# Decode attention behind the K and V steps, q earlier, f multiplied into B, the recurrence on VectorE

## The chip, the cores and the metric

The kernel runs on all 8 cores of one Trainium2 chip. Each core has five engines that run their own instruction streams beside each other: TensorE (PE; matmuls), VectorE (DVE), ScalarE (ACT), GpSimd (POOL) and SyncE (SP, which here issues transfers). They wait for one another by semaphores. Transfers between HBM and the on-chip memory are done by 16 DMA engines a core; most are issued by SP, and some, the gathers of cache pages above all, by GpSimd. The metric is the device time of the slowest core in microseconds (us), lower is better.

## What is computed

One inference step of one layer, in float32. A prompt of 512 positions and 8 sequences with 4 new tokens each pass through it. The weights `w_in` give u, q, k, v, the forget gates and two sigmoid gates:

```python
z = rms_norm(x, norm_g) @ w_in
u, q, k, v, f_logit, gate_ssm, gate_att = jnp.split(z, SPLIT_POINTS, axis=-1)
# S5 branch, 64 groups of 16 channels, 64 complex states each
e = abar - 1;  f = e / a;  bbar = f[..., None] * b          # complex
h[t] = abar * h[t - 1] + bbar @ u[t]
y = gelu(Re(c @ h) + d * u);  y_ssm = y * sigmoid(y @ w_glu + b_glu)
# attention with forget gates: causal for the prompt; for a new token over
# 16 cached pages of 128 rows (found by a page table) and the new rows
s = q @ k.T * scale + decay;  y_att = softmax(s) @ v
merged = sigmoid(gate_ssm) * (y_ssm @ w_br_ssm) + sigmoid(gate_att) * (y_att @ w_br_att)
x = x + merged @ w_out
x = x + (silu(xn @ w_ffn_gate) * (xn @ w_ffn_up)) @ w_ffn_down
```

The lines on S5 and on attention are shortened from the reference. Outputs are the new x, k, v, the forget gates' logarithms and the last S5 states.

## The kernel before

Each core owns 64 prompt positions and one sequence's 4 new tokens, 68 positions (`OWN`). What attention and the state at the core's first position need of the other prompt positions it computes itself: u, k and v for all 516 positions, the window. Everything else is for its 68 own positions.

All large weights stream through in 464 units of 512 KB (`w_raw`, 128x1024 float32). ScalarE copies a unit into `w_hi` (L426), a shorter format, VectorE subtracts that from the unit and puts the rest in its place as `w_lo` (L434), and TensorE multiplies hi by hi, hi by lo and lo by hi. SP issues the transfers in the order of the units; a unit waits for its slot of `w_raw`, and ScalarE for a slot of `w_hi`. A unit of the window takes 48 matmuls (L458, `window_product`), the others ("small") six matmuls of 512 columns (L444 to L448, `product`).

There is no scheduler. Each engine's stream is written out by hand, step by step, and constants at the top of the file say which piece stands behind which step. The stages are:

- the window, steps m = 0 to 47, two steps to a tile: u in tiles 0 to 7, k in 8 to 15, v in 16 to 23. Behind some steps stand small units: the 16 units of q behind m = 33 to 37 (`Q_STEPS`), 24 of the 64 gate units behind m = 39 to 46 (`G_STEPS`). The S5 set-up, the k norms (square root on ScalarE, a reciprocal L1845 and a product L1846 on VectorE) and the turns of V (L1201) lie between these.
- the rest: 40 gate units, counted by k, with prompt attention for the heads in pairs (scores L1325, values L1344), 16 pages of K (`decode_scores`, L1361) and the sums y over the states (L1383) between them; 8 GLU units with the decode probabilities and first values; 16 units of the SSM branch (`ys`) with the other pages of V (L1443); 16 of the attention branch, 32 of the output projection, 176 of the FFN (w_gate, w_up), and 88 of w_down.

A page of K or V is one gather of 512 KB, issued by GpSimd (L813) into a ring of 4 buffers for K and 6 for V. GpSimd issues in order, and the gathers stand at the end of its stream. Ahead of them are the S5 set-up, the multiplication of BU by f (L786 to L791, 6 operations for each of 8 tiles) and the recurrence, `next_state`: 68 positions of three dependent operations, a product of 128x128 (L767), a sum (L769) and a sum into `hs` (L770), both 128x64. The decode scores get their decay from a matmul at the head of each group of four pages (the seed, L1356), which takes `decay_4` that VectorE spreads (L1883). `c_q` (L1288, L1290, at `CQ_STEP` 40) puts the query's own cumulated decay on the score rows; `cum_s` and `cum_p` (L1807, L1812) are its inputs.

The raw ring has 4 slots in the late window, 6 behind the first q step and 10 in the rest (`RAW_SLOTS`, `RAW_PHASES`).

Of the kernel before, what the change touches and what calls it, by code (L numbers as in the profile page):

```python
# [15 lines left out]
F32 = mybir.dt.float32  # L16
# [6 lines left out]
P = 128  # L23
# [30 lines left out]
Q_STEPS, G_STEPS = (33, 34, 35, 36, 37), tuple(range(39, 47))  # L54
# [43 lines left out]
RAW_SLOTS = (0, 1, 2, 3, 4, 5, 6, 7), (0, 1, 2, 3), (1, 2, 3, 0, 8, 9), (2, 3, 0, 8, 9, 10, 11, 12, 13, 1)  # L98
# [3 lines left out]
RAW_PHASES = u_win(HS_STEP), u_win(Q_STEPS[0]), U_REST  # L102
# [7 lines left out]
Q_TURN_STEP = 38  # L110
LF_STEP = 5
TOT_STEP, LATER_STEP = 19, 24
B_STEP, C_STEP = 22, 29
BU_STEP = 25
Z_COL = 300
CQ_STEP = 40
Y_STEP = 30
PAIR_STEP, PAIR_EACH = 4, 9
DEC_STEP = 5
NEW_STEP = 38  # L120
PROB_STEP = 2
# [30 lines left out]
def page_ring():  # L152

    slot = [i % K_RING for i in range(N_PAGES)] + [i % V_RING for i in range(N_PAGES)]
    before = [max((j for j in range(i) if slot[j] == slot[i]), default=None) for i in range(2 * N_PAGES)]
    return slot, before, [slot[:i + 1].count(slot[i]) for i in range(2 * N_PAGES)]
# [15 lines left out]
def build(nc, a):  # L172
# [10 lines left out]
    class Area:  # L183
# [78 lines left out]
    decay = in_s("decay", [P, PAGE])  # L262
    tot_past = in_s("tot_past", [P, 2])
# [46 lines left out]
    bu_sb = at("bu_sb", [P, 2, 2, 4, OWN], F32, o_v1)  # L310
    bu_im = at("bu_im", [P, 2, 4, OWN], F32, o_v1 + 2 * 2 * 4 * OWN * 4)
# [11 lines left out]
    decay_4 = in_x("decay_4", [P, 4, PAGE])  # L323
    page = [in_x(f"page{i}", [P, HEADS * P]) for i in range(2)]
    in_x = Area(o_past_ring, o_a)
    scores = in_x("scores", [ROWS, N_PAGES * PAGE])
    page += [in_x(f"page{i}", [P, HEADS * P]) for i in range(2, K_RING)]
    page += [at(f"page{i}", [P, HEADS * P], F32, o_v + (i - K_RING) * HEADS * P * 4) for i in range(K_RING, V_RING)]
# [5 lines left out]
    prob_d = at("prob_d", [P, N_PAGES, ROWS], F32, o_v + 8192)  # L334
# [40 lines left out]
        + [o_u, o_u + SLOT] + [o_ring_x + i * SLOT for i in range(4)]  # L375
# [4 lines left out]
    over_b, in_window = raw_at[8:10], raw_at[10:] + hi_at[4:]  # L380
# [3 lines left out]

    page_slot, page_before, page_times = page_ring()
# [189 lines left out]
    s_cq, s_cqc = sem("c_q_spread"), sem("c_q_copied")  # L575
# [13 lines left out]
    s_npt, s_drec = sem("new_prob_copied"), sem("decode_sum_inverse")  # L589
# [15 lines left out]
    with nc.Block() as block:  # L605

        @block.sync
        def _(sp):
# [14 lines left out]
            for m in range(2, N_WIN * UW):  # L623
# [39 lines left out]
        def _(pool):  # L663
# [117 lines left out]
            for t in range(KH):  # L781
                pool.wait_ge(s_buc, t + 1)
                rows = slice(4 * t, 4 * t + 4)
                fr, fi = (f_fac[:, c, rows].unsqueeze(2).broadcast_to([P, 4, OWN]) for c in range(2))
                b_re, b_im = bu_sb[:, t % 2, 0, :, :], bu_sb[:, t % 2, 1, :, :]
                step.also(pool.tensor_tensor(hs[:, 0, rows, :], b_re, fr, ALU.mult))  # L786
                step.also(pool.tensor_tensor(hs[:, 1, rows, :], b_re, fi, ALU.mult))
                step.also(pool.tensor_tensor(bu_im[:, 0, :, :], b_im, fi, ALU.mult))
                step(pool, pool.tensor_tensor(bu_im[:, 1, :, :], b_im, fr, ALU.mult))
                step.also(pool.tensor_tensor(hs[:, 0, rows, :], hs[:, 0, rows, :], bu_im[:, 0, :, :], ALU.subtract))  # L790
                step(pool, pool.tensor_tensor(hs[:, 1, rows, :], hs[:, 1, rows, :], bu_im[:, 1, :, :], ALU.add))  # L791
                pool.sem_inc(s_hin, 1)

            pool.wait_ge(s_const, 80)
# [4 lines left out]
            for x, t in [(h_0[:, :, :], OWN_P)] + [(hs[:, :, :, t - 1], t) for t in range(OWN_P + 1, OWN)]:  # L799
                next_state(x, t)  # L800
# [1348 lines left out]
```

## Time and profile before

| | |
|---|---|
| median of the runs shown | 1091.51 us (1089.66 to 1091.85) |
| profiled execution | 1100.29 us; span 1098.1 us on core 1 |
| spans of the 8 cores | 1089.4 to 1098.1 us |
| mean granted TensorE clock | 0.981 to 0.986 of full speed |
| busy of the span | PE 93%, DVE 71%, ACT 55%, POOL 29% |
| HBM read | 268.40 MB, 245 GB/s over the span |
| first gate unit of the rest, first GLU unit, first SSM branch unit | 420.8, 535.3, 559.7 us |

The profile records one execution on its slowest core. The span is the time from the first to the last instruction of that core; the execution's own time lies 2.2 us above it. An engine's busy share is an average over stages with different limits, so the stages are read one by one: which wait ends last in each. Busy TensorE counts matmuls that are pipelined, so that groups of it overlap.

### The profile page before, as it was taken

The numbers are of one execution on the slowest core, as the hardware profiler recorded it, in microseconds if no ns is written. First come the engines' busy times: TensorE is split into PE (matmuls) and PEld (weight loads), VectorE is DVE, ScalarE is ACT, GpSimd is POOL, SyncE is SP. The second block draws the span as 40 slices with busy tenths as digits, with TensorE's granted clock in tenths as the row PEclk, the third lists the DMA queues.
The fourth block names the chain that finished last, engine by engine and source line by source line (L and its number), as shares of the span: only waits on it lengthen the run. The fifth ranks groups of instructions, "written<-read, shape, count | busy, mean of one in ns | idle before, by whom it ended". The sixth has DMA issues, their size and how long they took to land.

```text
span 1098.1 us, 15987 instructions; the slowest of 8 cores (1089.4 to 1098.1 us)
## 1 busy us (share of the span) xinstructions
PE 1023.7 (93%) x6196; PEld 693.9 (63%) x6196; DVE 781.4 (71%) x993; ACT 606.6 (55%) x737; POOL 314.3 (29%) x513
## 2 busy tenths in 40 slices
PE   5899999999989998799888998999999999999998
PEld 4799999999868885445554554544544444444443
DVE  5977778655765547376665987887877778777776
ACT  5513343323443436355764777776766666666665
POOL 2684440465998888221140000000000000000000
PEclk9989999999999999799899999999999999999999
DMA  8412140323764559999999999999999999999996
GB/s 271 155 61 78 59 134 22 88 78 110 219 194 155 185 203 276 260 314 292 302 294 325 319 325 334 323 331 325 330 331 322 335 320 338 324 324 334 323 334 215
DMA packets 75451, 270.63 MB, mean 246 GB/s; under 512 B 10140, under 2 KB 10308, under 8 KB 74540
## 3 DMA queue, kind: packets, MB, share of 16 engines
q1 hardware_dynamic: 68976, 251.12, 70.6%
q0 software_dynamic: 5248, 18.22, 5.7%
q8 instruction: 49, 0.80, 0.3%
q10 hardware_dynamic: 1152, 0.28, 0.1%
q14 instruction: 26, 0.21, 0.1%
HBM read 268.40 MB, written 1.18 MB: 245 GB/s over the span
## 4 chain that ended last, share of the span: by engine, by line
PE 37%; DMA 31%; POOL 14%; DVE 9%; ACT 5%; issue 4%; SPq 0%; POOLq 0%; ACTq 0%; DVEq 0%
DMA w_raw<-w_up 17%; PE ps L458 15%; DMA w_raw<-w_down 8%; PE ps L448 6%; DVE w_lo L434 6%; POOL h_prod L767 5%; PE ps L444 5%; PE ps L445 4%; POOL h_t L769 4%; POOL hs L770 4%; ACT w_hi L426 3%; DMA x_raw<-x_t 2%; DMA page<-cache_v,idx 2%; PE ps L1175 1%; DMA w_raw<-w_out 1%
## 5 line engine op out<-in xcount | busy, mean ns | idle before, releaser
L434 DVE TENSOR_TENSOR w_lo<-w_raw,w_hi 128x1024 fp32r<-128x1024 f32 x464 | 570.6, 1237 | 274.4 <-ACT w_hi L426 268.4
L426 ACT ACTIVATE w_hi<-w_raw 128x1024 fp32r<-128x1024 f32 x464 | 489.3, 1059 | 442.2 <-PE ps L458 133.5
L458 PE MATMUL ps<-xn_hi,w_hi 128*128 128x258 f32 x768 | 163.4, 295 | 2.9 <-DVE stage L1731 2.9
L458 PE MATMUL ps<-xn_lo,w_hi 128*128 128x258 f32 x768 | 158.3, 288 | 0.0
L444 PE MATMUL ps<-w_hi,x_hi 128*68 128x512 f32 x352 | 140.5, 399 | 5.0 <-ACT w_hi L426 4.4
L445 PE MATMUL ps<-w_hi,x_lo 128*68 128x512 f32 x352 | 138.4, 393 | 0.0
L458 PEld LDWEIGHTS ps<-xn_hi,w_hi 128*128 128x128 f32 x768 | 123.5, 195 | 6.7 <-DVE stage L1731 3.1
L458 PEld LDWEIGHTS ps<-xn_lo,w_hi 128*128 128x128 f32 x768 | 122.4, 195 | 0.2
L448 PE MATMUL ps<-w_lo,x_hi 128*68 128x512 f32 x352 | 115.9, 410 | 6.4 <-DVE w_lo L434 1.4
L458 PE MATMUL ps<-xn_hi,w_lo 128*128 128x258 f32 x768 | 100.9, 284 | 0.0
L458 PEld LDWEIGHTS ps<-xn_hi,w_lo 128*128 128x128 f32 x768 | 96.4, 190 | 0.4 <-issue 0.4
L448 PEld LDWEIGHTS ps<-w_lo,x_hi 128*68 128x68 f32 x352 | 39.6, 138 | 67.5 <-DVE w_lo L434 58.2
L444 PEld LDWEIGHTS ps<-w_hi,x_hi 128*68 128x68 f32 x352 | 48.5, 138 | 51.1 <-ACT w_hi L426 19.1
L444 PE MATMUL ps<-w_hi,h_hi 128*68 128x512 f32 x176 | 70.3, 399 | 1.1 <-ACT w_hi L426 1.0
L445 PE MATMUL ps<-w_hi,h_lo 128*68 128x512 f32 x176 | 69.2, 393 | 0.0
L445 PEld LDWEIGHTS ps<-w_hi,x_lo 128*68 128x68 f32 x352 | 48.6, 138 | 26.4
L448 PE MATMUL ps<-w_lo,h_hi 128*68 128x512 f32 x176 | 58.4, 413 | 3.0
L767 POOL TENSOR_TENSOR h_prod<-hs,coef 128x128 f32<-128x128 f32 x66 | 50.2, 761 | 5.2
L769 POOL TENSOR_TENSOR h_t<-h_prod 128x64 f32<-128x64 f32 x68 | 43.5, 640 | 5.3
L448 PEld LDWEIGHTS ps<-w_lo,h_hi 128*68 128x68 f32 x176 | 18.9, 138 | 35.5 <-DVE w_lo L434 32.4
L770 POOL TENSOR_TENSOR hs<-h_t,hs 128x64 f32<-128x64 f32 x68 | 38.8, 570 | 5.3
L444 PEld LDWEIGHTS ps<-w_hi,h_hi 128*68 128x68 f32 x176 | 24.2, 138 | 25.4 <-ACT w_hi L426 9.1
(392 smaller groups left out, 1273.2 us busy)
## 6 DMA issues: line engine op xcount, KB each, us to landing
w_raw<-w_up SPq DMA_DIRECT2D x176, 512.0 KB, 12.7
w_raw<-w_down SPq DMA_DIRECT2D x88, 512.0 KB, 12.8
w_raw<-w_gate SPq DMA_DIRECT2D x64, 512.0 KB, 6.2
w_raw<-w_kvu SPq DMA_DIRECT2D x48, 512.0 KB, 5.2
w_raw<-w_out SPq DMA_DIRECT2D x32, 512.0 KB, 8.4
w_raw<-w_q SPq DMA_DIRECT2D x16, 512.0 KB, 5.0
w_raw<-w_br_ssm SPq DMA_DIRECT2D x16, 512.0 KB, 8.6
w_raw<-w_br_att SPq DMA_DIRECT2D x16, 512.0 KB, 6.4
```

What stands on the lines that cost most here:

```text
L426: act.activation(w_hi[hi_slot[n]][:, :], w_raw[s][:, :], ACT.Copy).then_inc(s_hi, 1)
L434: eng.tensor_tensor(w_lo[s][:, :], w_raw[s][:, :], w_hi[hi_slot[n]][:, :].bitcast(F32), ALU.subtract)\
L444: pe.matmul(out, hi(KU * j + kt), whi[:, cols], start=j == 0 and kt == 0, stop=False)
L445: pe.matmul(out, lo(KU * j + kt), whi[:, cols], start=False, stop=False)
L448: mm = pe.matmul(out, hi(KU * j + kt), wlo[:, kt * NT:(kt + 1) * NT], start=False, stop=j == units - 1 and kt == KU - 1)
L458: mm = pe.matmul(ps[:, bank + half, 0:HT], w[:, kt * P:(kt + 1) * P], x[:, s * KW + kt, half * HT:(half + 1) * HT], start=first, stop=last ...
L767: step(pool, pool.tensor_tensor(h_prod[:, :, :, :], x.unsqueeze(1).broadcast_to([P, 2, 2, STILES]), coef[:, :, :, :], ALU.mult))
L769: step(pool, pool.tensor_tensor(h_t[:, :, :], h_prod[:, :, 0, :], h_prod[:, :, 1, :], ALU.add))
L770: step(pool, pool.tensor_tensor(hs[:, :, :, t], h_t[:, :, :], hs[:, :, :, t], ALU.add))
L1175: mm = pe.matmul(ps[:, 5, m * 16 * BLOCKS:(m + 1) * 16 * BLOCKS], pw_nat[:, w % 2, s, g, :, :].rearrange("p c n -> p (c n)"), u_nat[:, w / ...
```

## The change

- q stands behind steps 24 to 28, and its turn at 29. No gate stands in the window: all 64 gate units are in the rest.
- The recurrence goes from GpSimd to VectorE, five positions behind each step from 33 to 46 (`H_STEP`, `H_EACH`).
- The pages of K stand behind steps 33 to 38 (3, 3, 3, 3, 2, 2), new scores behind 38, exponentials 39, the turns of the probabilities 40 and 41, the pages of V behind 42 to 47 (3, 3, 3, 3, 2, 2). One ring of 4 buffers serves both. `c_q` goes from step 40 to 34.
- f is turned (step 19), spread over the channels by 64 matmuls with a 32-column stationary (steps 20 and 21) and multiplied into B by VectorE (`times_f`, twice six operations of 512 columns). BU then goes from its bank into `hs` by ScalarE, and GpSimd's 48 operations go.
- GpSimd gathers right behind the S5 set-up. c_t (1 MB) is loaded by GpSimd once all pages are used; x_own once y is summed.
- Raw slots: six from step 24 to 33, ten others in the rest, two of them free only when the pages are used. The k sums use other banks, at even steps.
- Prompt attention starts at k = 5 (was 4) with 12 units to a pair of heads (was 9). The new token's values stand at k = 5, the turn of the decode rows at k = 8.

Cut to its core, the diff is:

```diff
-Q_STEPS, G_STEPS = (33, 34, 35, 36, 37), tuple(range(39, 47))
+Q_STEPS, G_STEPS = (24, 25, 26, 27, 28), ()
-RAW_SLOTS = (0, 1, 2, 3, 4, 5, 6, 7), (0, 1, 2, 3), (1, 2, 3, 0, 8, 9), (2, 3, 0, 8, 9, 10, 11, 12, 13, 1)
+RAW_SLOTS = (0, 1, 2, 3, 4, 5, 6, 7), (0, 1, 2, 3, 14, 15), (1, 2, 3, 0), (0, 1, 2, 10, 11, 12, 13, 8, 9, 3)
-PAIR_STEP, PAIR_EACH = 4, 9
+PAIR_STEP, PAIR_EACH = 5, 12
+H_STEP, H_EACH = 33, 5
+K_STEPS = {33: range(0, 3), 34: range(3, 6), 35: range(6, 9), 36: range(9, 12), 37: range(12, 14), 38: range(14, 16)}
+NEW_STEP, EXP_STEP, PROB_STEP = 38, 39, 40
+V_STEPS = {42: range(0, 3), 43: range(3, 6), 44: range(6, 9), 45: range(9, 12), 46: range(12, 14), 47: range(14, 16)}
-K_RING, V_RING = 4, 6
+RING = 4
...
# GpSimd
-            for x, t in [(h_0[:, :, :], OWN_P)] + [(hs[:, :, :, t - 1], t) for t in range(OWN_P + 1, OWN)]:
-                next_state(x, t)
...
+            gather(0)
+            gather(1)
+            pool.wait_ge(s_bu, KH)
+            for i in range(2, N_PAGES):
+                gather(i)
...
+            pool.wait_ge(s_pgu, 2 * N_PAGES)
+            pool.dma_start(c_t[:, :, :, :], a["c_t"]).then_inc(s_lfp, 16)
...
# VectorE
+            def times_f(half):
+
+                eng.wait_ge(s_disc, 32)
+                eng.wait_ge(s_ff, half + 1)
...
+                dve.also(eng.tensor_tensor(fb_tmp[:, 0, :, :], b_im, f_im, ALU.mult))
+                dve(eng, eng.tensor_tensor(fb_tmp[:, 1, :, :], b_re, f_im, ALU.mult))
+                dve.also(eng.tensor_tensor(b_re, b_re, f_re, ALU.mult))
+                dve(eng, eng.tensor_tensor(b_im, b_im, f_re, ALU.mult))
+                dve.also(eng.tensor_tensor(b_re, b_re, fb_tmp[:, 0, :, :], ALU.subtract))
+                dve(eng, eng.tensor_tensor(b_im, b_im, fb_tmp[:, 1, :, :], ALU.add))
+                eng.sem_inc(s_bbar, 1)
+            def next_state(x, t):
+
+                dve(eng, eng.tensor_tensor(h_prod[:, :, :, :], x.unsqueeze(1).broadcast_to([P, 2, 2, STILES]),
+                                           coef[:, :, :, :], ALU.mult))
+                dve(eng, eng.tensor_tensor(h_t[:, :, :], h_prod[:, :, 0, :], h_prod[:, :, 1, :], ALU.add))
+                dve(eng, eng.tensor_tensor(hs[:, :, :, t], h_t[:, :, :], hs[:, :, :, t], ALU.add))
...
+                if m >= H_STEP:
+                    for x, t in positions[H_EACH * (m - H_STEP):H_EACH * (m - H_STEP + 1)]:
+                        next_state(x, t)
...
# TensorE
+            def spread_f(half):
+
+                pe.wait_ge(s_ftc, 1)
+                if half:
+                    pe.wait_ge(s_bbar, 1)
...
+            def decode_scores(p):
+
+                gr, b = divmod(p, 4)
+                bank = 4 + gr % 2
+                if b == 0:
+
+                    pe.wait_ge(*((s_dev, gr - 1) if gr >= 2 else (s_hin, KH)))
+                    pe.wait_ge(s_d4, gr + 1)
...
+                pe.wait_ge(s_page[p % RING], 16 * (p // RING + 1))
...
+                for p in K_STEPS.get(m, ()):
+                    decode_scores(p)
...
+                for p in V_STEPS.get(m, ()):
+                    decode_values(p)
```

How the order moves is shown at three places. TensorE behind step 35 of the window in the kernel before (the row with w_lo of 258 columns ends the step's window product; the rows behind it are q units):

```order
L458 MATMUL ps<-xn_hi,w_lo_190 128x258 x16
L444 MATMUL ps<-w_hi_203,xn_hi 68x512
L445 MATMUL ps<-w_hi_203,xn_lo 68x512
L444 MATMUL ps<-w_hi_203,xn_hi 68x512
L445 MATMUL ps<-w_hi_203,xn_lo 68x512
L448 MATMUL ps<-w_lo_187,xn_hi 68x512 x2
```

and TensorE behind step 34 of the changed one:

```order
L454 MATMUL ps<-xn_hi,w_lo_189 128x258 x16
L1333 MATMUL ps<-ones,cum_p 128x2 x4
L1335 MATMUL ps<-ones,cum_s 128x2
L1210 MATMUL ps<-page_138,qz 32x128 x8
L1205 MATMUL ps<-decay_91,sel_row 128x512
L1210 MATMUL ps<-page_135,qz 32x128 x8
L1210 MATMUL ps<-page_136,qz 32x128 x8
L454 MATMUL ps<-xn_hi,w_hi_206 128x258 x2
```

Where units of q stood, three pages stand now, and c_q ahead of them. VectorE around c_q in the kernel before, at step 39 (w_lo rows are the split of weight units):

```order
L434 TENSOR_TENSOR w_lo_196<-w_raw_182,w_hi_203 128x1024
L1802 MEMSET qz 128x256
L1804 COPY qz<-q_t 128x4x4 x2
L1807 TENSOR_TENSOR cum_s<-sel_s,cum 8x128
L1812 TENSOR_TENSOR cum_p<-sel_p,cum 8x512
L1719 COPY v_nat<-ps 128x4x128
```

and in the changed one, from the fifth position of step 33 to the first of step 34:

```order
L1733 TENSOR_TENSOR h_prod<-h_run,coef 128x128
L1735 TENSOR_TENSOR h_t<-h_prod 128x64
L1736 TENSOR_TENSOR hs<-h_t,hs 128x64
L1741 TENSOR_TENSOR decay_91<-decay,page_of 128x512
L1907 RECIPROCAL k_root<-k_root 128x516
L1908 SCALAR_TENSOR_TENSOR k_t<-k_t,vecs,k_root 128x516
L430 TENSOR_TENSOR w_lo_189<-w_raw_173,w_hi_205 128x1024
L1827 TENSOR_TENSOR cum_s<-sel_s,cum 8x128
L1833 TENSOR_TENSOR cum_p<-sel_p,cum 8x512
L1733 TENSOR_TENSOR h_prod<-hs,coef 128x128
```

Five positions, the last K tile's norm and the spread of the decay stand ahead of c_q's inputs now. GpSimd from the last position of the recurrence to the gathers, before:

```order
L767 TENSOR_TENSOR h_prod<-hs,coef 128x128
L769 TENSOR_TENSOR h_t<-h_prod 128x64
L770 TENSOR_TENSOR hs<-h_t,hs 128x64
L805 TENSOR_SCALAR c_t<-c_t 128x32x32
L807 DMA k_out<-k_t 1024x1x68
L817 COPY st_own<-hs 128x64
L818 COPY st_own<-hs 128x64
L820 DMA st_out<-st_own 128x128
L813 DMA page_134<-cache_k,idx 128x1024
```

and from the end of the S5 set-up in the changed one:

```order
L753 TENSOR_TENSOR h_run<-h_prod 128x32
L766 COPY coef<-a_bar 128x32
L767 COPY coef<-a_bar 128x32
L768 COPY coef<-a_bar 128x32
L769 TENSOR_SCALAR coef<-a_bar 128x32
L776 DMA page_135<-cache_k,idx 128x1024
L776 DMA page_136<-cache_k,idx 128x1024
```

No recurrence stands ahead of the first gather any more.

## Rows read from the trace of the kernel before

The page gives engine times; TensorE is PE, its weight loads PEld.

**Rows 1.** The chain that ended last (part 4 of the page): shares by engine and by line.

```profile
PE 37%; DMA 31%; POOL 14%; DVE 9%; ACT 5%; issue 4%; SPq 0%; POOLq 0%; ACTq 0%; DVEq 0%
DMA w_raw<-w_up 17%; PE ps L458 15%; DMA w_raw<-w_down 8%; PE ps L448 6%; DVE w_lo L434 6%; POOL h_prod L767 5%; PE ps L444 5%; PE ps L445 4%; POOL h_t L769 4%; POOL hs L770 4%; ACT w_hi L426 3%; DMA x_raw<-x_t 2%; DMA page<-cache_v,idx 2%; PE ps L1175 1%; DMA w_raw<-w_out 1%
```

**Rows 2.** Stretches of the span: start:end, us; busy by engine; PEclk, DMA share, GB/s.

```profile
440.00:460.00 20.00, 12.64 (x87) 7.24 (x87) 5.41 (x7) 6.42 (x7) 4.10 (x4) 0.67 0.97 250
...
535.00:560.00 25.00, 19.07 (x141) 12.15 (x140) 13.15 (x19) 21.30 (x33) 3.48 (x4) 0.86 0.95 286
...
670.00:820.00 150.00, 143.08 (x584) 72.47 (x585) 119.97 (x113) 107.53 (x115) 0.00 (x0) 1.00 1.00 329
```

**Rows 3.** ScalarE's weight copies in 460:560 and 680:1080: busy, mean ns, idle before, releasers.

```profile
L426 ACT ACTIVATE w_hi<-w_raw 128x1024 fp32r<-128x1024 f32 x38 | 39.5, 1053 | 34.6 <-PE ps L448 34.6
...
L426 ACT ACTIVATE w_hi<-w_raw 128x1024 fp32r<-128x1024 f32 x251 | 265.5, 1060 | 123.4 <-DMA w_raw<-w_up 75.8 <-DMA w_raw<-w_down 39.0 <-PE ps L448 8.1
```

**Rows 4.** The chain in order of time: start us, us, what.

```profile
178.36 5.87 PE ps L458 x48
...
259.58 5.83 PE ps L458 x48
...
436.17 11.14 DMA page<-cache_k,idx
...
573.16 17.18 DMA page<-cache_v,idx
...
1087.86 1.24 DVE w_lo L434
```

**Rows 5.** First use by TensorE of tiles xo_hi, y_hi, ys_hi: ns min/median/max, first, last start.

```profile
L444 PE MATMUL ps<-w_hi,xo_hi x80: 387/397/696, 420.8 to 534.3; 128*68 128x512 f32 x80
...
L444 PE MATMUL ps<-w_hi,y_hi x16: 388/392/774, 535.3 to 554.9; 128*68 128x512 f32 x16
...
L444 PE MATMUL ps<-w_hi,ys_hi x32: 390/400/477, 559.7 to 596.7; 128*68 128x512 f32 x32
```

**Rows 6.** TensorE in order of time, 271 to 277: start us, us, instruction.

```profile
271.95 0.40 PE L444 MATMUL ps<-w_hi,xn_hi 128*68 128x512 f32 x1
...
273.35 0.39 PE L444 MATMUL ps<-w_hi,xn_hi 128*68 128x512 f32 x1
...
276.14 1.03 PE L1309 MATMUL ps<-stage,ones 128*128 128x258 f32 x4
```

**Rows 7.** TensorE groups: busy us, mean ns, idle before and releaser.

```profile
L1361 PE MATMUL ps<-page,qz 128*32 128x128 f32 x256 | 10.7, 288 | 12.8 <-DMA page<-cache_k,idx 12.8
...
L1254 PE MATMUL ps<-ident,q_nat 68*128 68x68 f32 x8 | 0.7, 234 | 4.6 <-DVEq L1754 4.6
```

**Rows 8.** VectorE groups, shapes apart.

```profile
L1845 DVE RECIPROCAL k_root<-k_root 128x516 f32<-128x516 f32 x8 | 27.0, 3377 | 5.6 <-ACT k_root L981 5.1
...
L1883 DVE TENSOR_TENSOR decay<-decay,page_of 128x512 f32<-128x512 f32 x4 | 2.8, 709 | 0.0
...
L521 DVE TENSOR_TENSOR pw<-pw_e 128x128 f32<-128x128 f32 x4 | 1.3, 336 | 0.1
...
L521 DVE TENSOR_TENSOR pw<-pw_e 128x64 f32<-128x64 f32 x4 | 0.9, 225 | 0.1
```

**Rows 9.** VectorE in order of time, 183 to 200.

```profile
187.35 0.75 DVE L1709 TENSOR_REDUCE w_sum<-w_prod 128x16 f32<-128x256 f32 x2
```

**Rows 10.** GpSimd: the tile hs, and the gathers of K pages.

```profile
L770 POOL TENSOR_TENSOR hs<-h_t,hs x68: 354/362/1425, 280.8 to 427.9; 128x64 f32<-128x64 f32 x68
...
L813 POOL DMA_INDIRECT page<-cache_k,idx x16 | 16.8, 1053 | 53.2 <-PE ps L1361 52.1 <-issue 1.1
```

**Rows 11.** DMA issues (part 6 of the page): count, KB each, us to landing.

```profile
w_raw<-w_up SPq DMA_DIRECT2D x176, 512.0 KB, 12.7
...
w_raw<-w_gate SPq DMA_DIRECT2D x64, 512.0 KB, 6.2
w_raw<-w_kvu SPq DMA_DIRECT2D x48, 512.0 KB, 5.2
```

More of the change, by code:

```diff
@@ L149, in units_ahead, with step_of @@
     return ahead[0], ahead[1:]
[L152 to L156, printed above, removed]
+def step_of(page):
+    return next(m for m, pages in K_STEPS.items() if page in pages)
 def two_pi_parts():
@@ L322, in build @@
     prob_t = in_x("prob_t", [P, SEQ // P, P])
[L323 to L328, printed above, removed]
+    scores = at("scores", [ROWS, N_PAGES * PAGE], F32, o_v1)
+    page = [at(f"page{i}", [P, HEADS * P], F32, o) for i, o in enumerate((o_u + 2 * SLOT, o_u + 3 * SLOT, o_w, o_w + SLOT))]
     mask_p = at("mask_p", [P, SEQ], F32, o_bs)
@@ L1015, in _ @@
                .then_inc(s_yah, 1)
+            act.wait_ge(s_otr, 1)
+            for g in range(2):
+                act.activation(ya_hi[:, 4 * g:4 * g + 4, OWN_P:OWN], decode_out(g), ACT.Copy).then_inc(s_yah, 1)
             def glu_gate(t):
@@ new lines, in spread_f @@
+            def spread_f(half):
+                pe.wait_ge(s_ftc, 1)
+                if half:
+                    pe.wait_ge(s_bbar, 1)
+                for c in range(2):
+                    for j in range(4):
+                        for g in range(4):
+                            row = c * STILES + 4 * (4 * half + j) + g
+                            mm = pe.matmul(ps[32 * g:32 * g + 32, 6 + c, j * P:(j + 1) * P],
+                                           ident[0:2 * STILES, row:row + 1].broadcast_to([2 * STILES, 32]), f_t[:, :],
+                                           start=True, stop=True)
+                mm.then_inc(s_ff, 1)
@@ new lines, in decode_scores @@
+            def decode_scores(p):
[4 more added lines that the diff above has]
+                    pe.wait_ge(s_d4, gr + 1)
+                    pe.matmul(ps[:, bank, :], sel_row[:, :], decay_4[:, :, :].rearrange("p b n -> p (b n)"), start=True,
+                              stop=False, skip_group_check=True).then_inc(s_d4u, 1)
+                pe.wait_ge(s_page[p % RING], 16 * (p // RING + 1))
+                for h in range(HEADS):
+                    r = slice(32 * (h % 4), 32 * (h % 4) + 32)
+                    mm = pe.matmul(ps[r, bank, b * P:(b + 1) * P], qz[:, h, :], page[p % RING][:, h * P:(h + 1) * P],
+                                   start=False, stop=h >= HEADS - 4, skip_group_check=True)
+                mm.then_inc(s_pgu, 1)
@@ new lines, in new_scores @@
+            def new_scores():
+                pe.wait_ge(s_kn, HEADS)
+                pe.wait_ge(s_win, NEW_STEP // UW)
+                out = ps[:, 0, 0:DEC_SEQ]
+                pe.matmul(out, sel_s[:, :], neg_cum[:, SEQ:T], start=True, stop=False, skip_group_check=True)
+                for h in range(HEADS):
+                    r = slice(32 * (h % 4), 32 * (h % 4) + 32)
+                    mm = pe.matmul(ps[r, 0, 0:DEC_SEQ], qz[:, h, :], k_t[:, h, SEQ:T], start=False, stop=h >= HEADS - 4,
+                                   skip_group_check=True)
+                mm.then_inc(s_dsc, 1)
@@ new lines, in decode_values @@
+            def decode_values(p):
+                i = N_PAGES + p
+                if p < N_PAGES:
+                    pe.wait_ge(s_dpc, DEC_GROUPS)
+                    pe.wait_ge(s_page[i % RING], 16 * (i // RING + 1))
+                else:
+                    pe.wait_ge(s_npt, 1)
+                    pe.wait_ge(s_vnew, 1)
+                for h in range(HEADS):
+                    r, cols = slice(32 * (h % 4), 32 * (h % 4) + 32), slice(h * P, (h + 1) * P)
+                    stationary, values = (prob_d[:, p, r], page[i % RING][:, cols]) if p < N_PAGES else \
+                        (new_pt[:, r], v_new[:, cols])
+                    mm = pe.matmul(ps[r, 5, (h // 4) * P:(h // 4 + 1) * P], stationary, values, start=p == 0 and h < 4,
+                                   stop=p == N_PAGES, skip_group_check=True)
+                mm.then_inc(s_pgu if p < N_PAGES else s_pv, 1)
```

430 lines of the change are left out of this document (188 added, 242 removed).

## The prediction

> **What bounds the kernel now.** I read the chain of waits first, then the stretches, then what ScalarE's copies wait for, because a weight unit starts its way with that copy. The chain has three owners: PE 37%, DMA 31% (transfers of w_up and w_down, 25%) and POOL 14% (the recurrence and what follows it) [rows 1]. They follow one another. Up to 420 us the window steps set the pace, then the gates, and the end belongs to the weights in flight: from 670 on the DMA share is 1.00 at 329 GB/s [rows 2].
>
> The DMA share alone misleads between 440 and 560: it reads 0.95 to 0.97, yet only 250 to 286 GB/s move [rows 2]. The copies settle it. In 460 to 560 all of their 34.6 us of idle time ended with a matmul of TensorE, which frees the w_hi buffer; in 680 to 1080, 114.8 of 123.4 us ended with a landing [rows 3]. A unit of w_gate lands after 6.2 us, one of w_up after 12.7 [rows 11]. So up to the SSM branch (559.7 us, first use of ys_hi [rows 5]) TensorE is late, and behind it the transfers are: 524,288 B at 329 GB/s is 1.59 us a unit, more than the 1.40 us that TensorE takes for one ((276.14 - 271.95) / 3 [rows 6]). What the change saves of TensorE counts up to 560 us; what it saves of bytes counts behind that.
>
> **Part by part.** The sum is made on the profiled execution: span 1098.1, its own time 1100.29; the median shown is 1091.51, 8.8 lower, so I carry the difference over, not the time.
>
> *Up to step 33.* In the kernel before, the window of step 32 ends at 259.58 + 5.83 = 265.4 [rows 4]. Earlier now: 16 q units at 1.40 = 22.4 and their turn 0.7 [rows 6, 7]. Spreading f is 64 matmuls of a 32-column stationary, as a page of K has 8 and takes 10.7 / 16 = 0.67 [rows 7]: 5.4, and 0.2 for turning f. The second half of the spread needs the bank that times_f empties. VectorE reaches the end of its step 20 at 187.35 + 0.75 = 188.1 [rows 9]; six operations of 512 columns at 0.71 [rows 8] end at 192.4. TensorE leaves step 21's window at 178.36 + 5.87 = 184.2 [rows 4], plus 2.9 for the turn and the first half, plus some 1.4 that I allow for the power matmuls: 188.5. Wait: 3.9. GpSimd's 48 operations on BU go; they lay beside TensorE, so they give nothing. Sum 32.6: step 33 starts at 298.0.
>
> *Steps 33 to 47.* Before: 265.4 to 420.8 (first use of xo_hi [rows 5]), 155.4. Out go 40 small units (16 q, 24 gates) at 1.40 = 56.0, and the q turn with its wait, 0.7 + 4.6 [rows 7]; 94.1 stay. In come 16 K pages 10.7, 14 of the 16 V pages ahead of the last window's end 9.4, four seeds of some 1.0, four turns of probabilities at the 0.6 of four 128-column transposes, 0.7 for the new scores: 27.2. New waits: c_q stands at step 34 and not 40. Ahead of it VectorE has the tile of V, five positions, a spread of the decay, the last K tile's reciprocal (3.38 [rows 8]) and its product 0.8, two weight splits and the 0.8 + 0.3 of cum_p and cum_s, together some 15; TensorE has one window and three pages since the step before, 8.7. Queued behind c_q on TensorE are the page scores and window 35, and for them wait both split buffers. I take 6.3, and 1.5 for a clock at its lower level behind it, as the 12.8 us wait brought the clock to 0.67 [rows 2, 7]. The seed of the third page group costs 1.4, the row maximum 1.0. Together 10.2. First gate: 298.0 + 94.1 + 27.2 + 10.2 = 429.5.
>
> The recurrence on VectorE is the term without a row of its own. Contiguous operations of the same sizes take 0.34 and 0.23 [rows 8]; three in a dependent chain with 0.03 between: 0.88 a position. GpSimd's own third operation took 0.36 undisturbed and up to 1.43 [rows 10], so three of that are 4.3 at the worst; below 0.88 nothing suggests itself, since the reads here are strided. I take 0.88, the row of the engine that will run it. A step of VectorE is then 4.4 + 1.24 (split) + 0.8 (tile, every second step 0.84 of V and 0.68 of its copy) + 0.6 (decay and scores, spread over the steps) = 7.0, beside a TensorE step of (94.1 + 27.2) / 15 = 8.1. TensorE covers it up to 1.1 a position.
>
> The Trainium skill (SBUF — State Buffer, section "SBUF: two separate sides") has VectorE with two SBUF inputs and a GpSimd operation that reads SBUF take one shared port pair in turn, each for its whole instruction. The 0.36 against 1.43 of rows 10 agrees; by that rule the 1.43 does not follow the recurrence to VectorE, since no GpSimd arithmetic stands beside it any more, and the sum stays at 0.88 instead of 4.3 a position.
>
> *Pages.* A step with three pages moves 4 units of 512 KB, 2.1 MB in 8.7 us = 241 GB/s, under the 329 seen. The ring holds 4: the fourth gather behind a use has some 7.4 us to land. A unit took 5.2 in the window and 6.2 among the gates, 12.7 under saturation [rows 11]; the bounds are no wait, and 5.3 x 8 steps of three pages = 42 us. I take no wait, nearest to 5.2 and 6.2.
>
> *Gates and GLU.* Before, 420.8 to 535.3 [rows 5] = 114.5: 40 units 56.0, 16 pages 10.7, four seeds 4.0, the 12.8 us wait for the first page [rows 7]; 31.0 stay (prompt attention, y, V turns, small waits). After: 64 units 89.6, the 31.0, two V pages 1.3, the new token's values and turn 2: 123.9. c_t (1 MB) and x_own lie beside this and are hidden by the transfers' slack here, 64 x (1.94 - 1.59) = 22 us. GLU ran 24.4 [rows 5]; without probabilities and values it is 8 x 1.40 and two turns, 13. SSM branch starts at 429.5 + 123.9 + 13 = 566.4, later than before by 6.7.
>
> *From there.* 538.4 us before, to 1098.1. The same 328 units follow a full ring of ten. Gone are the V pages still to come: the last was issued at 573.16 and landed 17.18 later [rows 4]; about seven were issued after 560, 7 x 1.60 = 11.2. Added: some 1.0 for a first wait of the branch. End: 566.4 + 538.4 - 11.2 + 1.0 = 1094.6, 3.5 under before. With the other reading of the tail (c_q's wait partly inside slack, prompt waits gone with pairs 12 units apart instead of 9) it is 6. I take 4.0: 1091.5 - 4.0 = **1087.5**.
>
> **Rivals.**
> A, the pages' bytes count in full. If the new waits (3.9, 6.3, 1.5, 1.4, 1.0) mostly fall into slack and the gates run at the transfers' rate, 14 us of waits and some of 16 us of gate slack go: -15 to -21, 1071 to 1076. For: transfers are late for 430 us [rows 3]. Against: the copies' waits on PE.
> B, no change. Everything up to the SSM branch is TensorE's, so a start 11 us later gives back all the bytes. That is 4 to 5 us more than the 6.7 summed: 1089 to 1094. For: the 6.7 is the sum of ten small terms, each rounded. Against: the waits of the prompt chain may shrink with 12 units to a pair.
> C, slower, VectorE sets steps 33 to 46. It decides from 1.1 a position on. At 1.5 (one operation of three held up to half a microsecond each) a step is 7.5 + 2.6 = 10.1 against 8.1: 14 x 2.0 = 28, of which some 8 replace c_q's wait: 1087.5 + 20 = 1107. For: strided operands and the stretch of rows 10, now with the gathers beside it. Against: GpSimd no longer computes there.
> D, slower, pages land late in the window, because their issue is held while VectorE works. A GpSimd instruction was stretched by 1.43 - 0.36 = 1.07 [rows 10]; three gathers each stretched so put the last landing at 6.2 + 3.2 = 9.4, against 7.4: 2.0 x 8 steps = 16, 1103. With 12.7 it would be 1130. For: one ring of 4, and a VectorE that is busy for 7.0 of 8.1 us. Against: a gather's issue took 1.05 on the mean [rows 10].
>
> The Trainium skill (same page, same section) says of such a DMA that GpSimd cannot write its descriptors while VectorE holds the shared ports. The 1.05 shows no such hold; but no gather in this trace stands beside a dense stream of VectorE, and for that I put D at 0.12 instead of 0.08.
>
> **How the numbers follow.** This kernel's measurement can tell about 0.2%, 2.2 us. Forecast (2.2 to 12 faster) 0.40, A 0.15, B 0.18, C 0.15, D 0.12. Faster 0.55, same 0.18, slower 0.27. The forecast's own range is 1080 to 1089; the range of 8 in 10 reaches from A's middle to C: 1072 to 1107.
>
> **What would show it.** Right: the span's end moves less than the gates; first use of xo_hi near 430, ys_hi near 566, from there to the end about 528; GpSimd without the recurrence, VectorE at 0.88 a position and free before TensorE needs it; a wait of some 6 us at c_q; the copies in the gates waiting on PE, at 600 to 1080 on landings. Wrong: VectorE on the chain through steps 35 to 46 (C); pages as releasers of TensorE there (D); ys_hi before 555 (A), or a stretch behind ys_hi that is not about 11 us shorter, which would mean that bytes did not set the end.

## The result: slower by 2.1%, and the profile after

The changed kernel takes 1114.39 us (median of 4, 1111.67 to 1116.53), the kernel before 1091.68 us (4 runs, 1089.66 to 1092.11) in the same comparison: ratio 1.0209, 95% interval 1.0187 to 1.0231. Beside before on two other chips, later, it came to 1.0182 (1.0107 to 1.0257) and 1.0228 (1.0185 to 1.0272). The forecast was 1087.5 within 1072 to 1107, faster.

In the two calls of E1 to E4 and E5 to E8 the cores of one die ran at a granted clock of 0.88 to 0.90 (seen in the kernel before as well, E5), so there the traces are read on the other die and the medians are given only beside before's.

The trace after is read on core 1, as the one of before was (span 1106.1; the slowest core, 5, has 1109.8). First the starts of the stages, which answer to [rows 5]: first use of the gates' input, of y and of the SSM branch's input (nanoseconds min/median/max, first and last start).

```profile
L440 PE MATMUL ps<-w_hi,xo_hi x128: 387/392/695, 450.7 to 574.4; 128*68 128x512 f32 x128
L440 PE MATMUL ps<-w_hi,y_hi x16: 390/392/431, 575.3 to 585.7; 128*68 128x512 f32 x16
L440 PE MATMUL ps<-w_hi,ys_hi x32: 387/397/675, 589.7 to 613.1; 128*68 128x512 f32 x32
```

The gates start at 450.7 where before had 420.8, though 24 gate units left the window; the SSM branch starts at 589.7, 30.0 later than before. From there to the end it is 516.4 us, against 538.4. So the whole loss lies ahead of the gates, and a part of it comes back at the end (how much of that is the change's, E5 shows). The stretches of the changed kernel (columns as in [rows 2]) say what kind of loss it is:

```profile
170.00:306.00 136.00, 128.48 (x985) 116.56 (x984) 94.90 (x129) 52.69 (x90) 20.15 (x33) 0.95 0.34 108
306.00:450.00 144.00, 121.77 (x1305) 112.30 (x1308) 97.26 (x261) 22.27 (x28) 30.62 (x34) 0.91 0.55 175
450.00:590.00 140.00, 128.76 (x723) 75.94 (x715) 105.73 (x116) 102.31 (x115) 3.94 (x3) 0.97 0.88 289
...
700.00:980.00 280.00, 271.50 (x1113) 139.26 (x1113) 228.07 (x205) 199.35 (x202) 0.00 (x0) 1.00 1.00 332
```

In 306 to 450, steps 33 to 47, TensorE is idle for 22 of 144 us, its clock is granted at 0.91, and the DMA share is 0.55: neither TensorE's work nor the transfers fill this stretch. The waits of TensorE from 170 to 455 (line, releaser: us in total, times, longest) name who does:

```profile
PE ps L1333 <- DVEq L1838: 10.4, 1, 10.4
PE ps L1205 <- DVE decay L1741: 7.1, 1, 7.1
PE ps L1192 <- DVEq L1726: 4.9, 1, 4.9
PE ps L454 <- issue: 4.8, 1, 4.8
PE ps L1299 <- DVEq L1777: 2.6, 1, 2.6
```

Five waits, each once: c_q (L1333, step 34), the seed of the fourth page group (L1205, step 37), the second half of f's spread (L1192, step 21), the window of step 40 that waits for the row maximum (named "issue"; it starts at the moment when VectorE has finished that maximum), the turn of q (L1299, step 29). Together 29.8 us, all of them on VectorE, none on a page; three of them, 22.3 us, lie in steps 33 to 47. VectorE itself is not full: it is busy for 97.26 of the 144 us. Its weight split in 306 to 450 (busy us, mean ns, idle time just before it, releaser) shows where the rest goes:

```profile
L430 DVE TENSOR_TENSOR w_lo<-w_raw,w_hi 128x1024 fp32r<-128x1024 f32 x12 | 14.7, 1223 | 35.0 <-ACT w_hi L422 34.9
```

VectorE stands still for 34.9 us in front of 12 splits, because ScalarE has not written w_hi yet; and ScalarE's copies (L422) wait there mostly for transfers, 95.9 of 111.6 us idle. One such place in order of time, first on ScalarE (start, us, idle before), then on VectorE, around c_q:

```profile
316.67 1.06 ACT L422 ACTIVATE w_hi<-w_raw 128x1024 fp32r<-128x1024 f32 x1 [6.44 <-DMA w_raw<-w_kvu]
...
325.09 1.06 ACT L422 ACTIVATE w_hi<-w_raw 128x1024 fp32r<-128x1024 f32 x1 [7.36 <-DMA w_raw<-w_kvu]
```

```profile
310.26 0.69 DVE L1741 TENSOR_TENSOR decay<-decay,page_of 128x512 f32<-128x512 f32 x1
317.77 1.23 DVE L430 TENSOR_TENSOR w_lo<-w_raw,w_hi 128x1024 fp32r<-128x1024 f32 x1 [6.83 <-ACT w_hi L422]
...
319.58 0.28 DVE L1733 TENSOR_TENSOR h_prod<-h,coef 128x128 f32<-128x128 f32 x1
...
324.92 3.37 DVE L1907 RECIPROCAL k_root<-k_root 128x516 f32<-128x516 f32 x1
...
330.34 0.67 DVE L1833 TENSOR_TENSOR cum_p<-sel_p,cum 8x512 f32<-8x512 f32 x1
```

The unit split at 317.77 is the one four places ahead: TensorE needs it three steps later. With four raw slots its transfer can only begin when TensorE leaves the unit of step 33, at 312.4; it lands some 4 us later, is copied at 316.67 and split at 317.77. For 6.83 us VectorE waits for that with the V tile, five positions, the reciprocal and c_q's inputs in its queue, none of which needs that unit. TensorE comes to c_q at 320.7 and gets it at 331.1.

### The profile page after: what moved, and what is told of

It reads as the page before. It is cut to its first block, busy times and chain, and to the rows that moved or that the text cites. A ratio compares the mean times of both kernels' runs of the same rounds, so it can differ in the third digit from the quotient of the medians.

```text
span 1109.8 us, 16220 instructions; the slowest of 8 cores (1099.1 to 1109.8 us)
## 1 busy us (share of the span) xinstructions
PE 1037.9 (94%) x6325; PEld 729.0 (66%) x6325; DVE 842.3 (76%) x1209; ACT 601.8 (54%) x736; POOL 142.0 (13%) x262
## 4 chain that ended last, share of the span: by engine, by line
PE 63%; DMA 19%; DVE 11%; ACT 4%; issue 2%; SPq 1%; DVEq 0%; ACTq 0%
PE ps L454 21%; PE ps L444 12%; PE ps L440 11%; PE ps L441 11%; DMA w_raw<-w_down 8%; DMA w_raw<-w_up 7%; DVE w_lo L430 5%; ACT w_hi L422 3%; DMA x_raw<-x_t 1%; DMA w_raw<-w_kvu 1%; DMA w_raw<-w_gate 1%; PE ps L1137 1%; PE ps L1240 1%; PE ps L1151 1%; PE ps L1210 1%
## 5 line engine op out<-in xcount | busy, mean ns | idle before, releaser
L430 DVE TENSOR_TENSOR w_lo<-w_raw,w_hi 128x1024 fp32r<-128x1024 f32 x464 | 563.3, 1225 | 223.6 <-ACT w_hi L422 216.2
L422 ACT ACTIVATE w_hi<-w_raw 128x1024 fp32r<-128x1024 f32 x464 | 488.2, 1058 | 440.8 <-PE ps L454 138.8
L454 PE MATMUL ps<-xn_hi,w_hi 128*128 128x258 f32 x768 | 166.6, 299 | 8.3 <-issue 5.3
L440 PE MATMUL ps<-w_hi,x_hi 128*68 128x512 f32 x352 | 143.5, 408 | 3.3 <-ACT w_hi L422 3.0
L441 PE MATMUL ps<-w_hi,x_lo 128*68 128x512 f32 x352 | 142.1, 404 | 0.0
L454 PEld LDWEIGHTS ps<-xn_hi,w_hi 128*128 128x128 f32 x768 | 125.8, 199 | 13.4 <-issue 7.8
L444 PE MATMUL ps<-w_lo,x_hi 128*68 128x512 f32 x352 | 115.9, 412 | 3.4 <-DVE w_lo L430 0.8
L444 PEld LDWEIGHTS ps<-w_lo,x_hi 128*68 128x68 f32 x352 | 46.4, 143 | 50.1 <-DVE w_lo L430 26.9
L440 PE MATMUL ps<-w_hi,xo_hi 128*68 128x512 f32 x128 | 53.0, 414 | 0.0
L441 PE MATMUL ps<-w_hi,xo_lo 128*68 128x512 f32 x128 | 51.8, 404 | 0.0
L444 PE MATMUL ps<-w_lo,xo_hi 128*68 128x512 f32 x128 | 41.1, 403 | 0.0
```

What stands on the lines that cost most here:

```text
L422: act.activation(w_hi[hi_slot[n]][:, :], w_raw[s][:, :], ACT.Copy).then_inc(s_hi, 1)
L430: eng.tensor_tensor(w_lo[s][:, :], w_raw[s][:, :], w_hi[hi_slot[n]][:, :].bitcast(F32), ALU.subtract)\
L440: pe.matmul(out, hi(KU * j + kt), whi[:, cols], start=j == 0 and kt == 0, stop=False)
L441: pe.matmul(out, lo(KU * j + kt), whi[:, cols], start=False, stop=False)
L444: mm = pe.matmul(out, hi(KU * j + kt), wlo[:, kt * NT:(kt + 1) * NT], start=False, stop=j == units - 1 and kt == KU - 1)
L454: mm = pe.matmul(ps[:, bank + half, 0:HT], w[:, kt * P:(kt + 1) * P], x[:, s * KW + kt, half * HT:(half + 1) * HT], start=first, stop=last ...
```

## The experiments

**Theory Q** (order in the queue): what costs is that VectorE's stream, from step 33 on, begins each step with the split of a unit that has just been asked for. **Theory L** (load), the prediction's rival C in another size: the recurrence fills VectorE, wherever things stand in its queue.

**E1, the split at the end of the step.**

```diff
-                lo_to(eng, ahead[u_win(m)])
+                late = H_STEP <= m < N_WIN * UW - 1
+                if not late:
+                    lo_to(eng, ahead[u_win(m)])
...
+                lo_late(m)
```

`lo_late` makes the same split behind everything else of step m.

> Edit: in steps 33 to 46 VectorE splits the weight unit four places ahead at the end of its step instead of at its start; everything else as in the changed kernel (median 1114.4; waits of TensorE for VectorE on core 1: c_q at step 34 10.4 us, seed of the fourth page group at step 37 7.1, row maximum at step 40 4.8; first gate unit at 450.7). Theory Q (order in the queue): VectorE stands idle 6 to 9 us at the head of each step for a unit whose transfer starts only when TensorE frees the slot, and the positions, the norm, the decay and the scores queue behind it; so c_q's wait falls to 4 to 6, the seed's and the maximum's to under 2 each, first gate unit near 436, time 1098 to 1103. Theory L (load): the five positions themselves, 5 us a step, fill VectorE; the waits stay within 2 us of what they are, time 1110 to 1115.

Measured: first gate unit 432.6, 18.1 earlier; the span of core 1 1092.0 (after: 1106.1); median 1112.15 beside 1104.95 of before. The waits of TensorE in 170 to 435 (a row on V pages left out), and VectorE's idle time before the split from 291 to 432, which is one split more than steps 33 to 47:

```profile
PE ps L1192 <- DVEq L1726: 4.9, 1, 4.9
PE ps L1333 <- DVEq L1845: 4.1, 1, 4.1
PE ps L454 <- issue: 2.2, 1, 2.2
PE ps L1299 <- DVEq L1782: 2.0, 1, 2.0
```

```profile
L430 DVE TENSOR_TENSOR w_lo<-w_raw,w_hi 128x1024 fp32r<-128x1024 f32 x13 | 15.9, 1220 | 13.4 <-ACT w_hi L422 13.1
```

c_q 10.4 to 4.1, the seed 7.1 to nothing, the maximum 4.8 to 2.2 (a little over the 2 expected); the wait for w_hi 34.9 to 13.1, and to 7.3 in steps 33 to 47 alone. That is Q's, and L's forecast of unchanged waits falls: the same work in the same stream, and 29.8 - 13.2 = 16.6 us of the five waits are gone (1.9 for V pages have come, in two waits).

**E2, no recurrence.** The loop over the positions is left out of VectorE's stream; nothing else.

> Leaves out the recurrence: VectorE computes none of the 68 positions (y of the S5 branch and its states are not those of the reference); all waits and the order of the rest stay. Theory Q: the idle time at the head of each step stays, so c_q still waits about 5 us (10.4 less five positions of 0.99), the seed about 2, the maximum 0; first gate unit near 436, time 1097 to 1102. Theory L: with the 5 us a step gone every wait goes, c_q's too (under 1 us), first gate unit near 425, time 1085 to 1090.

Measured: first gate unit 431.2, span of core 1 1091.6, median 1114.99 beside 1104.95. The largest wait of TensorE, and VectorE's split in 300 to 430:

```profile
PE ps L1333 <- DVEq L1838: 7.8, 1, 7.8
```

```profile
L430 DVE TENSOR_TENSOR w_lo<-w_raw,w_hi 128x1024 fp32r<-128x1024 f32 x12 | 14.7, 1226 | 65.4 <-ACT w_hi L422 60.8 <-issue 4.5
```

67 us of work taken from VectorE give only 1.4 us more, in the first gate unit, than moving one split per step did. The first gate unit lies between Q's 436 and L's 425. The seed waits 0.3 and the maximum 1.2, but c_q 7.8, more than either theory said: Q had the idle time constant, but with the positions gone VectorE reaches the next split sooner and waits for that one instead (60.8 us before the splits, 34.9 with the positions). c_q's inputs stand behind two splits, and the second holds them now. So the positions and the waiting add up in the stream: without either, the seed's wait goes and the maximum's shrinks; c_q's is 7.8 with the waiting alone and 4.1 with the positions and little waiting.

**E3, the positions last.** The five positions move behind norm, decay and scores; the split stays at the head.

> Edit: the five positions stand at the end of each VectorE step, behind norm, decay and scores; the split of the unit four ahead stays at the head. Theory Q: c_q's inputs come no earlier, since the positions of step 33 and the split still stand ahead of them, so c_q's wait stays at 9 to 11; seed and maximum lose the five positions of their own step: 7.1 to 2 to 3, 4.8 to 0; first gate unit near 440, time 1102 to 1107. Theory L: the same work in another order, the first gate unit stays within 3 us of 450.7, time 1110 to 1115.

Measured: first gate unit 439.8, span of core 1 1102.1, median 1118.32 beside 1104.95. c_q 9.3 and the seed 1.9 are near Q's numbers; the maximum, 1.8, should have been 0. L's unchanged first gate unit (within 3 us of 450.7) fails. What the positions stood in front of in their own step comes in time; c_q, which has a whole step of them and a split ahead of it, does not.

**E7, one unit less ahead.** E1 leaves open whether the place of the 1.2 us split counts or the waiting for it. Here nothing moves; the split at the head is that of the unit three places ahead, which was asked for a step earlier.

```diff
-                lo_to(eng, ahead[u_win(m)])
+                lo_to(eng, min(ahead[u_win(m)], u_win(m) + 3) if H_STEP <= m < N_WIN * UW - 1 else ahead[u_win(m)])
```

> Edit: in steps 33 to 46 VectorE splits at the head of its step the unit three places ahead instead of four; nothing is moved. Theory Q, in its sharper form (what costs is that the unit four ahead has just been asked for and lands 4 to 6 us later, with everything behind it in the queue waiting): the unit three ahead has landed long since, VectorE's idle time at the head goes, and the waits come out as with the split at the end of the step: c_q 4 to 5, seed and maximum under 2, first gate unit 428 to 434, 12 to 18 us under the changed kernel. If instead it is the place of the 1.2 us split in front of the positions that counts, the waits shrink by no more than 1.2 each and the first gate unit stays above 445.

Measured (core 5): first gate unit 430.3, beside 449.2 of the changed kernel in the same call (E6); median 1106.47 against 1122.81 (lowest 1100.39 against 1120.79).

```profile
PE ps L1192 <- DVEq L1726: 4.9, 1, 4.9
PE ps L1333 <- DVEq L1838: 4.1, 1, 4.1
PE ps L454 <- issue: 2.9, 1, 2.9
PE ps L1299 <- DVEq L1777: 2.9, 1, 2.9
```

VectorE's idle time before the splits of steps 33 to 47 falls from 35.1 us (E6) to 11.9. The sharper form of Q holds: one number in one place, 1.5% of the time. The maximum's 2.9 is above the 2 expected.

**E5 and E6, the kernel before and the changed one again, on one chip.**

> The kernel before, unchanged, for the trace of a second execution beside the changed kernel's on one chip. If the stretch behind the SSM branch's first unit (538.4 us in the first trace of before, 516.4 in the changed one) is set by the bytes alone, it comes out at 516 + 11 = 527 to 530; if it is 538 again, the changed kernel gains another 10 us there that the bytes do not explain. Granted clocks: if the low clock of cores 4 to 7 (0.88 to 0.89 in the last four runs) belongs to the chip, it shows here too; if it belongs to the changed kernel, 0.98 as in the first trace.

> The changed kernel, unchanged, beside the others of this call: the same waits as in its first trace (10.4, 7.1, 4.8, 4.9, 2.6 on core 1, each within 1 us), since they come of the order in the queues and not of the chip; 1.5 to 2.5 per cent slower than before.

E5 gives a second trace of the end of the kernel. On core 5 of before:

```profile
L444 PE MATMUL ps<-w_hi,ys_hi x32: 390/422/692, 556.1 to 590.2; 128*68 128x512 f32 x32
```

With its span of 1085.0 the stretch is 528.9 (core 6: 526.9), and on core 5 of the changed kernel 1112.1 - 592.8 = 519.3. The difference is 9.6, near the 10.2 that the prediction counted for seven V pages' bytes. The 538.4 of the first trace was an execution that took some 10 us longer in that stretch, on all of its cores (534 to 538); it moved 324 GB/s from 600 to 700 us where E5's core 5 moved 333, and why, these runs do not show. E6 repeats the five waits on core 5 (c_q 9.5, seed 5.9, f 4.9, maximum 5.2, q 2.2; the seed 1.2 off, the others within 1) and the ratio, 1.0182.

**E4 and E10, all orders.** Split and positions last, in the order norm, decay and scores, positions, split; c_q's inputs in step 33, ahead of its positions; the halves of f's spread two steps apart; q's turn a step later.

```diff
-Q_TURN_STEP = 29
+Q_TURN_STEP = 30
...
-                if m - F_STEP in (1, 2):
-                    spread_f(m - F_STEP - 1)
+                if m - F_STEP in (1, 3):
+                    spread_f((m - F_STEP) // 2)
...
-                if m == CQ_STEP:
+                if m == CQ_STEP - 1:
                     eng.wait_ge(s_sels, 16)
...
+                states(m)
+                lo_late(m)
```

> Edit: split and positions both last in each VectorE step from 33 on, in the order norm, decay and scores, positions, split; c_q's inputs at the end of step 33 ahead of its positions; the two halves of f's spread two steps apart (20 and 22) instead of one; the turn of q at step 30 instead of 29. Nothing is left out. Theory Q: all five waits (4.9, 2.6, 10.4, 7.1, 4.8, together 29.8) fall to under 4 in sum, and some 5 to 8 us of half-speed clock behind them go too; first gate unit 414 to 420, time 1078 to 1084, faster than the kernel before (1091.7). Theory L: VectorE needs 5.0 + 1.2 + 1.2 + 0.7 us a step against 8.1 of TensorE with no room for any wait; the sum of waits stays above 15, time 1098 or more.

> The version with all orders changed, beside the one with the two further changes: 2 to 6 us slower than that (first gate unit 412, SSM branch at 555 to 557), still 0.7 to 1.2 per cent under the kernel before.

E4: first gate unit 412.7 (core 1; 414 to 420 expected), median 1094.94 beside 1104.95 of before. E10, on another chip: 1081.26 beside 1095.42, ratio 0.9879 (0.9863 to 0.9895); 1.2% faster than before with the whole of the change kept. The waits of TensorE in 170 to 415 of E10, and the split:

```profile
PE ps L1357 <- ACT new_sc L927: 1.8, 1, 1.8
PE ps L1151 <- ACT hs L916: 0.8, 1, 0.8
PE ps L1240 <- DMA page<-cache_v,idx: 0.4, 1, 0.4
```

```profile
L430 DVE TENSOR_TENSOR w_lo<-w_raw,w_hi 128x1024 fp32r<-128x1024 f32 x12 | 14.7, 1226 | 5.0 <-ACT w_hi L422 4.6
```

None of the five is left. The first gate unit comes 37.7 earlier than in the changed kernel, for 29.8 of waits. Part of the rest is TensorE's clock. The chain around c_q in the changed kernel (start us, us, what), and in E10:

```profile
331.12 1.86 PE ps L1333 x8
332.98 0.43 PE ps L1335 x2
333.41 1.01 PE ps L1210 x16
334.42 2.01 PE ps L1205 x2
```

```profile
307.31 0.98 PE ps L1333 x8
308.29 0.22 PE ps L1335 x2
308.51 0.57 PE ps L1210 x16
309.08 1.05 PE ps L1205 x2
```

The same matmuls take 5.31 us behind the 10.4 us wait and 2.82 without it: half the rate, the lower of the two levels (1.2 and 2.4 GHz). The seed and the two pages behind the 7.1 us wait take 3.71 (E10: 1.96), and the window of step 40, behind the 4.8, takes 8.00 instead of 6.00. In steps 33 to 47 that is 6.2 us.

**E8 and E9, two more of the kind.** To E4 are added: the exponentials of step 39 ahead of ScalarE's copy of the unit four ahead, and prompt attention from gate 8 instead of 5.

> The version with all orders changed, and two more of the same kind: ScalarE takes the exponentials of step 39 ahead of its copy of the unit four places on, and prompt attention starts at gate 8 instead of 5, so that the copy of the new values (4 us of wait on TensorE) has come. Theory Q: 2 to 3 us and 3 to 4 us less than the version with all orders, that is 5 to 7; first gate unit 410, about 1.5 per cent under the kernel before on the same chip. If the gates are held by the transfers instead, the 4 us come back as waits for w_hi and only 2 to 3 us remain.

> The version with all orders changed and the two changes around the gates, once more, for a trace: no wait of TensorE over 2 us between step 21 and the SSM branch on an undisturbed die but the waits of the prompt chain (4.0 in sum as before); first gate unit 409 to 412, SSM branch at 549 to 553, behind it 516 to 519 as in the changed kernel. Time 1.0 to 1.5 per cent under the kernel before. If the gates are held by the transfers, waits for w_hi stand there and the branch starts at 555 as in the version without the two.

E8: 1091.63 beside 1100.54, ratio 0.9887 (0.9813 to 0.9962); its traced execution took 3403 us and is not read. E9: 1082.76 beside 1095.42, 0.9889 (0.9874 to 0.9905), no better than E10 of the same call, which had been expected 2 to 6 us slower. The first gate unit came at 406.9 on core 1, 6.1 ahead of E10's, but the branch at 553.4, only 1.0 ahead of E10's 554.4. The two largest waits of TensorE in 400 to 555 of E9 tell why:

```profile
PE ps L1394 <- DVE prob L1946: 7.2, 4, 2.0
PE ps L1240 <- ACT v_new L971: 3.7, 1, 3.7
```

The new values (v_new) are wanted by two: prompt attention took their wait at gate 5, and without it the new token's own product at gate 5 (L1240) does. The wait moved (4.1 in E10, 3.7 here), and the prompt chain, now at other gates, waited 3.2 longer for its probabilities and 2.2 longer for their turned copies.

**E11 and E12, the copies.** The wait for the new values is the same mistake on ScalarE. TensorE's wait for them in E10:

```profile
PE ps L1384 <- ACT v_new L971: 4.1, 1, 4.1
```

At gate 4 the copy of a unit four ahead, which has not landed yet (ScalarE waits 3.8 and 1.1 us for two such units there), stands in front of their copy. So it goes behind, with prompt attention back at gate 5; the exponentials stay where E8 put them.

```diff
-                hi_to(act, ahead[U_REST + k])
                 if k == 4:
                     act.wait_ge(s_vtr, HEADS + 1)
...
+                hi_to(act, ahead[U_REST + k])
```

> The version with all orders changed, with the exponentials of step 39 ahead of ScalarE's copy of the unit four places on, and the copy of the new values ahead of such a copy too (gate 4); prompt attention starts at gate 5 as in the changed kernel, since its start at gate 8 only moved the wait. Theory Q: the two waits on ScalarE (1.8 to 3.1, and 3.3 to 4.8) go below 1.5 each, first gate unit 407 to 411, SSM branch 548 to 552, 4 to 7 us under the version with all orders, 1.5 to 1.9 per cent under the kernel before. If the new values wait for their own transfers or for the turn of V, the second wait stays and only the first one's 2 to 3 us are gained.

> The changed kernel, unchanged, on this call's chip: the sum of the five waits 26 to 30 us on an undisturbed die, first gate unit 445 to 452, the stretch from the SSM branch to the end 516 to 520; 1.5 to 2.5 per cent slower than before.

E11: 1069.03 beside 1092.54 of before, ratio 0.9785 (0.9767 to 0.9802): 2.2% faster than before, where the changed kernel in the same call (E12) is 2.3% slower. That is more than the 1.5 to 1.9% expected. First gate unit 408.3, the branch 543.4, earlier than the 548 to 552 expected; the new values' wait is 1.3; the gates' stretch to y shrank by 5 (408.3 to 528.8 against 413.0 to 538.5). The largest waits in 400 to 545:

```profile
PE ps L1394 <- DVE prob L1946: 4.4, 3, 2.0
PE ps L1461 <- ACT z_nat L1016: 2.8, 1, 2.8
PE ps L1384 <- ACT v_new L970: 1.3, 1, 1.3
```

E12's five waits are 10.1, 7.8, 4.9, 4.9 and 3.0 on core 1, 30.7 together, a little over the 26 to 30 expected; its stretch from the branch to the end 516.5.

## Why the prediction was wrong, point by point

*Right.* The bound by stages: the stretch behind the branch became 9.6 us shorter (E5 and E6), where seven V pages' bytes less the 1.0 added gave 10.2; no run separates the bytes from other causes there. Gates and GLU: 123.9 and 13 predicted, 124.6 and 14.4 measured. The price of the 16 q units and the wait for f's second half (3.9 predicted, 4.9 measured) were near; a half of f's spread took 1.9 us, and 3.6 behind the wait, against 2.7. Pages: no wait taken; TensorE waited for none ahead of 450 us on core 1 (1.2 us in E6 on core 5). A K page landed 5.3 and a V page 5.8 us after its issue, between the 5.2 and 6.2 that the prediction leaned on.

*The recurrence.* 0.88 us a position predicted. The three operations in 306 to 450:

```profile
L1733 DVE TENSOR_TENSOR h_prod<-hs,coef 128x128 f32<-128x128 f32 x66 | 25.3, 384 | 2.0
L1736 DVE TENSOR_TENSOR hs<-h_t,hs 128x64 f32<-128x64 f32 x68 | 19.0, 279 | 2.3
L1735 DVE TENSOR_TENSOR h_t<-h_prod 128x64 f32<-128x64 f32 x68 | 15.4, 226 | 2.3
```

0.38 + 0.23 + 0.28 and three gaps of 0.03: 0.99, under the 1.1 that TensorE covers. So rival C's point was not passed; the time came out near C's price (1107) by another way. E1 and E2 show it: the waits shrink with all positions in place, and without any position the first gate unit comes only 1.4 us earlier than in E1.

*The step that failed* is the term "New waits" of steps 33 to 47: 10.2 us, made of c_q 6.3, clock 1.5, seed 1.4, maximum 1.0. It measured 10.4, 7.1 and 4.8, 22.3, and behind them 6.2 us of half-speed matmuls: 28.5. I had priced c_q by VectorE's work ahead of it (15 us against 8.7) and left out that VectorE stands still in its queue, 6.83 us in that one place: the split at the head of each step waits for a transfer that starts when TensorE frees the slot. The late window's ring of raw slots goes from six to four in this very change, which the list of the change leaves out; no run keeps six, so the ring's own share is not shown, only that the age of the unit decides (E7). In the trace of before VectorE waits for w_hi too, 58.4 us between 265 and 420, and there TensorE waited for VectorE once, 4.6 us at q's turn. I read VectorE's cover as 7.0 us of work in 8.1, and called the rest free; it was the time in which it waited, in order.

*Other misses.* The gates came 21.2 us later than forecast (450.7 against 429.5), 8.3 of it up to step 33 (306.3 against 298.0). The turn of q waited 2.6, which I had at nothing, f's wait was 1.0 longer, and the clock was at its lower level behind both (the stretch 170 to 306 was granted 0.95); the rest is not split up. In steps 33 to 47 the waits and the clock were 18.3 over the sum, but the other terms took 115.9 instead of 121.3, so that 12.9 is left; with the true price of the waits the sum would have been 5.4 too high. The trace of before lay 8.6 us above its timed median, all of it behind the branch; since only the difference was carried over, this does not explain the miss.

*The rivals.* A failed: the waits did not fall into slack. With the orders mended the time falls to A's size and beyond (E10 -14.2, E11 -23.5, against -15 to -21), but because the waits were taken out. B failed: the time is above its 1089 to 1094. D failed: no page made TensorE late, and a gather's issue took 0.95 to 0.96 us on the mean here, with the dense stream of VectorE beside it, 1.05 before [rows 10]. The hold that the Trainium skill describes for descriptors written by GpSimd (SBUF — State Buffer, section "SBUF: two separate sides") does not show in these 32 gathers; most of VectorE's operations beside them are products and sums of two SBUF inputs.

## What to carry to other kernels

An engine's free time is not free for what stands behind a wait in its queue. Before work is moved to an engine, list for each step what its stream waits for and how old that thing is: a copy or a split of a unit whose slot has only just been freed belongs last in the step, behind everything that is ready. When one wait is to be removed, look who else wants the same tile before the gain is counted (E9), and move the producer instead (E11).

## What the runs showed of the hardware

The same 128x64 sum took 0.226 us with both inputs and the output in order, and 0.279 us where output and one input step through `hs` by 68 elements; the 128x128 product took 0.384 with a column of `hs` as input, and 0.280 and 0.291 in the two positions that start from a contiguous tile (h, h_run). A wait of 10.4 us of TensorE cost 2.5 us more in the matmuls right behind it, at the lower clock level. With a granted clock of 0.81 from 600 to 980 us and TensorE at 100% busy (core 5 in E4) the transfers still moved 329 GB/s; with 1.00 granted and TensorE at 97% (core 1 of the changed kernel, 700 to 980) they moved 332.
